# A fused decoder block: where ranking's query products, the key transposes and VectorE's work stand inside an HGRN head

**Profile.** The page is one execution under the profiler, slowest core; times in us unless marked ns, Lnnn a source line. Parts: engine busy times, 40 slices in busy tenths (PEclk is TensorE's granted clock), DMA queues, the critical chain, the costliest instruction groups (busy, mean ns, idle before and its releaser), DMA issues. The chain is left out here.

```text
span 5216.5 us, 51986 instructions
## 1 busy us (share of the span) xinstructions
PE 4269.0 (82%) x19476; PEld 2614.8 (50%) x19476; DVE 2548.0 (49%) x6173; ACT 665.6 (13%) x1420; POOL 2248.2 (43%) x2052
## 2 busy tenths in 40 slices
PE   8988987778989787899989887899998856666667
PEld 7866866655546465555446465555556522000000
DVE  2522026777533466744543367745553368445420
ACT  0112011112100111121210011122220000000000
POOL 0000001126655322377665322356665434777765
PEclk8989998889989887899999888899999976566689
DMA  4311434358889754689889855578889967999998
GB/s 144 109 44 38 153 131 140 120 173 280 324 323 366 294 200 172 219 322 328 308 318 371 316 200 201 203 277 306 311 300 341 351 209 251 388 408 405 408 384 348
DMA packets 370761, 1367.54 MB, mean 262 GB/s; under 512 B 41296, under 2 KB 45648, under 8 KB 363600
## 3 DMA queue, kind: packets, MB, share of 16 engines
q0 software_dynamic: 294912, 1073.87, 56.0%
q1 hardware_dynamic: 74448, 286.15, 15.2%
q10 hardware_dynamic: 1152, 4.19, 0.2%
HBM read 1359.85 MB, written 4.19 MB: 261 GB/s over the span
## 5 line engine op out<-in xcount | busy, mean ns | idle before, releaser
L434 PE MATMUL PS<-ARENA 128*128 128x256 f32 (+7 forms) x15184 | 3500.2, 467 | 853.8 <-DMA ARENA<-in_v,ARENA 429.7
L434 PEld LDWEIGHTS PS<-ARENA 128*128 128x128 f32 (+3 forms) x15184 | 2077.0, 179 | 2140.0 <-DMA ARENA<-in_v,ARENA 993.8
L1558 POOL DMA_INDIRECT ARENA<-in_u,ARENA x1024 | 1162.2, 1135 | 2469.3 <-DVE ARENA L1064 1353.1
L1064 DVE CUSTOM_DVE_ANT_0 ARENA<-ARENA 128x1024 f32<-128x1024 f32 x1024 | 1224.7, 1219 | 348.0 <-DMA ARENA<-in_u,ARENA 347.2
L1568 POOL DMA_INDIRECT ARENA<-in_v,ARENA x1024 | 1085.7, 1060 | 480.4 <-issue 264.8
L800 ACT ACTIVATE ARENA<-PS 128x256 f32<-128x256 f32 (+6 forms) x608 | 261.2, 442 | 2793.5 <-PE PS L434 2790.0
L1458 DVE TENSOR_REDUCE ARENA<-PS 128x1 f32<-128x144 f32 (+7 forms) x128 | 99.2, 775 | 633.7 <-PE PS L434 633.4
L1341 DVE SCALAR_TENSOR_TENSOR ARENA<-ARENA,PS 128x128 f32<-128x128 f32 x192 | 66.5, 346 | 304.6 <-PE PS L434 303.5
L434 PE MATMUL PS<-ARENA,ckvn 128*128 128x128 f32 (+1 forms) x1536 | 200.7, 279 | 9.9 <-ACT ARENA L959 9.2
L434 PE MATMUL PS<-krT,ARENA 64*128 64x512 f32 (+3 forms) x448 | 197.0, 520 | 0.0
L434 PE MATMUL PS<-ckvn,ARENA 128*128 128x512 f32 (+2 forms) x512 | 180.3, 473 | 7.0 <-ACT ARENA L800 5.9
(11 more groups left out here) (147 smaller groups left out, 1949.7 us busy)
## 6 DMA issues: line engine op xcount, KB each, us to landing
ARENA<-in_whg SPq DMA_DIRECT2D x144, 512.0 KB, 3.6
ARENA<-in_wmix SPq DMA_DIRECT2D x96, 512.0 KB, 5.8
ARENA<-in_wmix SPq DMA_DIRECT2D x32, 1024.0 KB, 6.2
ARENA<-in_wpq SPq DMA_DIRECT2D x64, 512.0 KB
ARENA<-in_wh SPq DMA_DIRECT2D x64, 448.0 KB, 4.9
ARENA<-in_wout SPq DMA_DIRECT2D x8, 2048.0 KB, 10.9
ARENA<-in_u,ARENA POOLq DMA_INDIRECT x1024, 6.6
ARENA<-in_v,ARENA POOLq DMA_INDIRECT x1024, 6.6
```

What stands on the lines that cost most here:

```text
L434: return pe.matmul(out, lhsT, rhs, start=start, stop=stop, skip_group_check=True)
L1064: dve.tensor_tensor_reduce(UR[slot], UR[slot], HB2[B // NB % 2][:, B % NB, :], 1.0, 0.0, ALU.mult, ALU.add, GA[B % 2][:, k:k + 1]).then_in ...
L1558: pool.indirect_dma_start(UR[n % NU], None, a["u"], bass.IndirectOffsetOnAxis(ap=EIDX2[part % 2][:, B % NB, k:k + 1], axis=0)).then_inc(go ...
```

**Timings so far.**

| | before |
| --- | --- |
| median of 3 runs | 5222.87 us |
| profiled execution, time | 5218.27 us |
| its span | 5216.5 us |
| TensorE busy | 4269.0 us (82%) |
| VectorE busy | 2548.0 us (49%) |
| GpSimd busy | 2248.2 us (43%) |
| ScalarE busy | 665.6 us (13%) |
| mean granted TensorE clock | 0.873 |
| HBM traffic over the span | 261 GB/s |

**Reference program.**

```python
def step(state, xs):                 # HGRN: the recurrence over chunks of 16 tokens
    qd, ks, iv, dec = xs
    o = jnp.einsum('bhck,bhkv->bhcv', qd, state)
    state = dec[..., None] * state + jnp.einsum('bhck,bhcv->bhkv', ks, iv)
    return state, o
...
    for l in range(DEPTH):
        proj = h @ w_in[l]
        hq, hf, hi, hg, cq, ckv, kr, ga, gb = jnp.split(proj, offsets, axis=-1)
        ya = hgrn2_branch(hq, hf, hi, hg, ...) @ w_proj_hgrn[l]
        yb = mla_branch(cq, ckv, kr, ...) @ w_proj_mla[l]
        mixed = (jax.nn.sigmoid(ga) * ya + jax.nn.sigmoid(gb) * yb) @ w_out[l]
        h = layer_norm(ALPHA * h + mixed, ...)
        ffn = peer_ffn(h, ...)
        h = layer_norm(ALPHA * h + ffn, ...)
...
def peer_ffn(h, w_query, sub_keys, u_table, v_table):
    q = (ht @ w_query).reshape(T, PEER_HEADS, 2, PEER_HALF)
    s = jnp.einsum('thpd,hpnd->thpn', q, sub_keys)
    s_top, i_top = lax.top_k(s, PEER_TOPK)
    cand = s_top[:, :, 0, :, None] + s_top[:, :, 1, None, :]
    best, sel = lax.top_k(cand.reshape(T, PEER_HEADS, PEER_TOPK * PEER_TOPK), PEER_TOPK)
    ...
        a = jnp.einsum('tkd,td->tk', jnp.take(u_table, eb, axis=0), xb)
        act = jax.nn.gelu(a) * gb
        return jnp.einsum('tk,tkd->td', act, jnp.take(v_table, eb, axis=0))
```

**Patch.** In TensorE's stream the 16 query products of a ranking head, issued in one block after step 1 before, become a generator. It is fed in between those of F and G, four matmuls a step from part 1 on (two in part 0, as before). The score products of ranking move from after step 5 to after the projection Q. The transposes of the next head's keys (`turn_keys`) move from the head's start to the end of the previous head. On VectorE the copy of the transposed keys (`turned_keys`) moves likewise, from the start of the head to the end of the previous one, ahead of the normalisation. The next head's chain of gates starts at step 2 (4 in part 0) instead of 5, `rank_on` takes 5 groups a step instead of 4 and 8 more after the steps, and the call that takes whatever is left of ranking (`rank_on(100)`) goes ahead of the normalisation instead of behind it. On ScalarE the sigmoid of F goes ahead of the evacuation of ranking's query products.

```diff
--- before.py
+++ after.py
@@ -511,8 +511,11 @@
                 pe.wait_ge(sem["wpq_in"], 32 * H + 32)
                 pe.wait_ge(sem["pse"], H)
                 for j in range(2):
-                    last = product(wide(2)[:, TOK * j:TOK * j + TOK], lambda kt: wpq[j][:, kt, :], lambda kt: HT[:, kt, :])
-                last.then_inc(sem["pq"], 1)
+                    for kt in range(KD):
+                        last = mm(wide(2)[:, TOK * j:TOK * j + TOK], wpq[j][:, kt, :], HT[:, kt, :], kt == 0, kt == KD - 1)
+                        if j and kt == KD - 1:
+                            last.then_inc(sem["pq"], 1)
+                        yield
 
             def rank_scores(H):
 
@@ -561,12 +564,14 @@
                     for _ in steps:
                         pass
 
-                def head(g, h, following):
+                def turn_keys(g):
                     pe.wait_ge(sem["ks32"], 2 * g + 2)
                     pe.wait_ge(sem["st"], g * NPAIR)
                     for b in range(NB):
                         last = pe.transpose(bank(5)[:, cols(b)], ks32[:, cols(b)], ident)
                     last.then_inc(sem["T"], 1)
+
+                def head(g, h, following):
                     pe.wait_ge(sem["ki"], g + 1)
                     pe.wait_ge(sem["qd16"], g + 1)
                     pe.wait_ge(sem["std"], g)
@@ -584,12 +589,15 @@
                     for b in range(NB):
                         mm(bank(6)[:, cols(b)], isb[:, cols(b)], sc[:, cols(b)], b == 0, True)
 
-                    more = iter(())
-                    if following:
-                        def both():
+                    def beside():
+                        if following:
                             yield from project(g + 1, "F")
+                        if part:
+                            yield from rank_queries(PH * (part - 1) + h)
+                        if following:
                             yield from project(g + 1, "G")
-                        more = both()
+
+                    more = beside()
                     pe.wait_ge(sem["qd32"], 2 * g + 2)
                     for p in range(NPAIR):
                         if p >= 2:
@@ -598,20 +606,19 @@
                         c = P * (p // 4)
                         u = bank(3 if p % 2 == 0 else 5)[:, 0:P]
                         mm(u, ksT[r:r + 32, c:c + P], isb[r:r + 32, c:c + P], True, True).then_inc(sem["St"], 1)
-                        next(more, None)
-                        next(more, None)
+                        for _ in range(4 if part else 2):
+                            next(more, None)
                         if p:
                             pe.wait_ge(sem["st"], g * NPAIR + p)
                         mm(bank(6)[:, 32 * p:32 * p + 32], Spp[p % 2] if p else S_all[:, h, :],
                            qd32[:, 32 * p:32 * p + 32], False, True).then_inc(sem["inter"], 1)
                         until(goal(part, "hgrn", (h + (p + 1) / 10) / HG))
-                        if part and p == 1:
-                            rank_queries(PH * (part - 1) + h)
-                        if part and p == 5:
-                            rank_scores(PH * (part - 1) + h)
                     all_of(more)
                     if following:
                         all_of(project(g + 1, "Q"))
+                        turn_keys(g + 1)
+                    if part:
+                        rank_scores(PH * (part - 1) + h)
                     until(goal(part, "hgrn", (h + 0.9) / HG))
                     pe.wait_ge(sem["sq"], g + 1)
                     mm(bank(4), ones, sqh, True, True).then_inc(sem["ms"], 1)
@@ -622,6 +629,7 @@
                 pe.wait_ge(sem["xt_in"], 16 * part + 16)
                 for name in "FGIQ":
                     all_of(project(HG * part, name))
+                turn_keys(HG * part)
                 for h in range(HG):
                     head(h + HG * part, h, h < HG - 1)
                 end_stage(pe, 5 * part)
@@ -786,7 +794,8 @@
 
             for h in range(PH):
                 H = PH * (PARTS - 1) + h
-                rank_queries(H)
+                for _ in rank_queries(H):
+                    pass
                 rank_scores(H)
                 for x in range(4):
                     until(goal(PARTS, "rank", (h - 1 + (x + 1) / 4) / PH))
@@ -890,11 +899,12 @@
                     H = PH * (part - 1)
                     if part and h >= 2:
                         softmax(H + h - 2)
-                    until(goal(part, "hgrn", (h + 0.3) / HG))
+                    until(goal(part, "hgrn", (h + 0.1) / HG))
+                    if following:
+                        forget(g + 1)
+                    until(goal(part, "hgrn", (h + 0.5) / HG))
                     if part:
                         rank_queries(H + h)
-                    if following:
-                        forget(g + 1)
                     until(goal(part, "hgrn", (h + 0.7) / HG))
                     if following:
                         gate(g + 1)
@@ -1321,10 +1331,12 @@
                     dve.wait_ge(sem["y"], g)
                     tt(t2, bank(1), sg2, ALU.mult).then_inc(sem["t2"], 1)
 
-                def head(g, h, following):
+                def turned_keys(g):
                     dve.wait_ge(sem["T"], g + 1)
                     dve.wait_ge(sem["inter"], g * NPAIR)
                     dve.tensor_copy(ksT, bank(5)).then_inc(sem["ksT"], 1)
+
+                def head(g, h, following):
                     dve.wait_ge(sem["M1"], g + 1)
                     tt(sc, bank(4), C[:, C_MA:C_MA + TOK], ALU.mult).then_inc(sem["sA"], 1)
                     dve.wait_ge(sem["M2"], g + 1)
@@ -1341,16 +1353,18 @@
                         stt(Spp[(p + 1) % 2] if p < NPAIR - 1 else S_all[:, h, :], Spp[p % 2] if p else S_all[:, h, :],
                             Dp[:, p:p + 1], bank(3 if p % 2 == 0 else 5)[:, 0:P], ALU.mult, ALU.add
                             ).then_inc(sem["st"], 1)
-                        if p == 5 and following:
+                        if p == (2 if part else 4) and following:
                             following_gates = chain(g + 1, h + 1)
-                        if p >= 5:
-                            next(following_gates, None)
-                        rank_on(4)
+                        next(following_gates, None)
+                        rank_on(5)
                         until(goal(part, "hgrn", (h + (p + 1) / 10) / HG))
                     all_of(following_gates)
+                    rank_on(8)
                     if following:
                         queries(g + 1)
+                        turned_keys(g + 1)
                     until(goal(part, "hgrn", (h + 0.9) / HG))
+                    rank_on(100)
                     dve.wait_ge(sem["std"], g + 1)
                     dve.reciprocal(rs, std).then_inc(sem["rs"], 1)
                     dve.wait_ge(sem["rs"], g + 1)
@@ -1360,12 +1374,12 @@
                     tt(YH[:, h, :], y1, t2, ALU.mult).then_inc(sem["y"], 1)
                     if following:
                         gate(g + 1)
-                    rank_on(100)
                     until(goal(part, "hgrn", (h + 1) / HG))
 
                 all_of(chain(HG * part, 0))
                 gate(HG * part)
                 queries(HG * part)
+                turned_keys(HG * part)
                 for h in range(HG):
                     head(h + HG * part, h, h < HG - 1)
                 end_stage(dve, 5 * part)
```

**Estimate beforehand.** Neither TensorE nor VectorE fills the HGRN stages; they wait for each other in turn. Three stages at some 52 us make 156 us, part 0 at most 5: 5223 - 160 = 5063 us, range 4990 to 5125.

**Outcome.** Run time went down by 2.9%.

The changed kernel took 5069.51 us (median of 4 runs, 5056.92 to 5078.66), the kernel before 5221.88 us beside it (4 runs, 5220.72 to 5225.14): a ratio of 0.9713, 95% interval 0.9689 to 0.9738, or about 152 us less.

What follows compares the result with a forecast made beforehand.

Steps and rivals of the forecast that it cites:

- The place and size of the gain: HGRN stages of parts 1 to 3: a head falls from 45 to about 38 us, some 52 us a stage, 156 us together.
- Part 0: Its HGRN stage, where TensorE is already busy 167 of 172 us, was to gain at most 5 us.
- VectorE's side: Per head in parts 1 to 3: 31 us of VectorE's own load plus about 4 to 5 us of remaining waits.
- TensorE's clock: HGRN stages of parts 1 to 3: without the gaps it rises from 0.83 to about 0.9.
- its load: TensorE's work per head in parts 1 to 3: 36 us at clock 0.83 becomes 33 us at about 0.9.
- the one on the keys: At a head's start TensorE idles for the transposed-key copy, 62.5 us a stage; turning and copying keys earlier removes this.
- two waits, each with its own remedy: TensorE's 77 us idle is met by earlier keys and ranking, VectorE's 83 us before state updates by four matmuls a step.
- Little VectorE work stands between the heads: Between heads, with keys copied earlier and ranking nearly finished within the steps, TensorE's waits shrink to a few us.
- the stages behind simply start earlier: Stages after the HGRN stages keep their length, so the gain of about 160 us reaches the kernel's end.
- The way to the other side: In parts 1 to 3 VectorE's step outlasts TensorE's: 10 us a head lost, 9 won, about 5245 us; slower: chance 0.04.

**Why the prediction was right, and which of its steps missed.**

The prediction was 5063 us with a range of 4990 to 5125 us; the kernel took 5069.51 us, against 5221.88 us before. The main cause of the measured gain lies in the HGRN stages of parts 1 to 3. VectorE stood empty for 7 to 10 us a head (part 2) while TensorE ran a block of 16 query products, and did the skipped ranking work at the head's end, where TensorE waited 9 us. Letting VectorE take 20 groups of ranking instead of 4 beside that block, with nothing else changed, brought the kernel from 5218.93 to 5100.2 us: 119 of the 152 us. In the three stretches from the first to the last state update of a stage, read from profiled executions, it gave 80.5 of the 149.1 us of the whole change, all of it idle time of TensorE (208.3 us before, 121.9 with this edit, 97.2 with the whole change).

The second part of the gain is TensorE's busy time for the same matmuls: 827.3 us in the three stretches before, 789.3 us with the change. It fell only where the query products were spread between other matmuls (787.1 to 807.3 us in four kernels); with the block kept it was 827.3 to 837.1 us in four kernels. The rest, about 25 us of idle time, goes with the other edits.

- The place and size of the gain were right. 52 us for each of three stages was predicted; the stretches shrank by 44.9, 52.8 and 51.4 us. A head was predicted at 38 us and takes 302 / 8 = 37.8 us in part 2. Part 0 was given at most 5 us and gained 0.4. The working fits less well than its result: 7 us a head for 8 heads are 56 us and not 52, and VectorE's side, 31 us of work and 4 to 5 us of waits, gives 36 us and not 38.
- TensorE's clock was put at about 0.9 without the gaps, and its load at 33 us a head; measured are 0.87 to 0.92 in the three stages and 270 / 8 = 33.8 us in part 2. The way there, busy time scaled by the mean granted clock (36 us x 0.83 / 0.9), does not hold by itself, so that the load came out is partly luck. These are part 2's stages before, with VectorE's 20 groups beside the block, and with the whole change (stretch, its length, busy us of TensorE, its weight loads, VectorE, ScalarE and GpSimd, granted clock, DMA share, GB/s):

```profile
1790.00:2145.00 355.00, 286.59 (x1436) 223.26 (x1436) 243.00 (x742) 52.32 (x86) 82.24 (x84) 0.84 0.55 191
1746.00:2072.00 326.00, 286.65 (x1441) 221.08 (x1439) 250.05 (x762) 54.73 (x88) 82.28 (x84) 0.87 0.61 212
1728.00:2030.00 302.00, 270.33 (x1443) 216.11 (x1443) 244.70 (x753) 53.34 (x88) 83.86 (x83) 0.92 0.65 223
```

  From the first row to the second the mean clock rises from 0.84 to 0.87 and the busy time stays, as only idle time goes; from the second to the third the busy time falls by 16 us. Shorter windows of the kernel before (stretch, TensorE busy us, granted clock, DMA share, GB/s) show what the clock does around one head's start:

```profile
1956.00:1959.00 3.00, 0.01 (x1) 1.00 0.78 250
1959.00:1962.00 3.00, 0.00 (x0) 0.75 0.75 269
1962.00:1965.00 3.00, 0.00 (x0) 0.50 0.01 5
...
1974.00:1977.00 3.00, 3.00 (x9) 0.50 0.01 3
1977.00:1980.00 3.00, 3.00 (x14) 0.91 0.33 94
```

  and of the kernel after:

```profile
1881.00:1884.00 3.00, 0.00 (x0) 0.64 0.86 300
1884.00:1887.00 3.00, 2.95 (x9) 0.50 0.68 202
1887.00:1890.00 3.00, 3.00 (x12) 0.72 0.52 186
1890.00:1893.00 3.00, 3.00 (x16) 1.00 0.00 0
```

  In the idle stretch the clock falls from 1.00 to 0.50, the lower of its two levels (2.4 and 1.2 GHz), and stays there while TensorE already works again. In these two heads the rows below 1.00 go from 1959 to 1980 us before and from 1881 to 1890 us after. The Trainium skill, "TensorE: Matmul & The Clock Gate", section "What's actually happening", says that the throttled state is the default and that activity releases it. These rows agree: the clock came back to 1.00 only after TensorE had worked again, from 1967.27 us before and from 1884.05 us after. Over the three stretches, in windows of 0.5 us, TensorE worked at the lower level for about 210 us before and 141 us after. If work at half the clock takes twice as long, this difference makes an estimated 34 of the 38 us of busy time. Why the kernels with the block work longer at the lower level, no run shows.
- The step that missed is the one on the keys. The prediction put turning and copying the keys earlier first among the reasons, since the trace put 62.5 us of waiting down to that copy. With the keys back at the head's start and all else as in the changed kernel, the stretches grow by 9.4 of the 149 us (the medians by 26 of 152). With only the 20 groups beside the block, the wait for the unmoved copy falls from 62.5 to 29.1 us. The wait belonged to the work ahead of the copy in VectorE's queue.
- The prediction treated VectorE's wait at the block and TensorE's wait at the head's end as two waits, each with its own remedy. The same run shows them as largely one: ranking work that VectorE did at the block, instead of at the head's end, halved TensorE's wait there.
- "Little VectorE work stands between the heads" was also wrong. In one head after, the last update starts at 1908.59 us and the masked scores are done at 1924.32 (1923.88 + 0.44), and VectorE is nearly never idle between. TensorE's wait was to shrink to a few us a head; it did, 29.4 / 8 = 3.7 us, but VectorE's waits, put at 4 to 5 us a head, are (302 - 245) / 8 = 7.1 us. The errors are small; VectorE's load of 31 us and 7.1 us of waits make the 38 us that the prediction gave to a head.
- That the place of ranking's remainder matters by itself, ahead of or behind the normalisation, was left open. With VectorE's ranking order changed alone (5 groups a step, 8 after the steps, the rest ahead of the normalisation) the kernel took 5186.46 us against 5218.93 us (ratio 0.9945), and where the wait for the copy fell to 29.6 us, 21.5 us of another wait appeared.
- That the stages behind simply start earlier held only nearly: 9.9 us of the stretches' gain came back outside them in the profiled execution. The part behind part 3's stretch took 1900.1 us instead of 1878.9, the parts between took less. No run settles whether this is the change; in the six other kernels measured the part behind lies between 1877.7 and 1891.5 us.
- The way to the other side, that VectorE's share of a step becomes the longer one and 10 us a head are lost, did not happen. TensorE waited for a state update for 1.9 us in part 2's stage.

How the gain divides is only partly settled, since the parts overlap. With one part of the change taken back, the stretches grow by 99.0 us (query products back in a block; up to 49 us of it may belong to the gate chain, which then has to start later), 51.5 us (VectorE's ranking order) and 9.4 us (keys). Put alone into the kernel before, the spread products, with ScalarE's new order, give 60.1 us and the ranking order 19.0 us. No run moved the gate chain, the keys or ScalarE's order alone in the kernel before.

**What to carry to other kernels.**

When two engines idle in turn and neither is full (here TensorE 75 and VectorE 110 of 360 us), look for the place where one of them runs a long block: what the other could have done in that time may be found later, in front of the next meeting of the two, as here. The releaser that a trace names is only the last instruction before the wait ended, here a copy of 0.42 us; read what stood ahead of it in its engine's queue, and where that engine was empty before. Before spreading a block over many steps, try to give the starved engine its work beside the block, which here was one number and more than half of the gain. Then count busy and idle time apart: filling the block took idle time away, and spreading it also made the same matmuls shorter. Count idle time on both engines, since reordering alone can rename a wait.

**What the runs showed of the hardware.**

A wait of TensorE can cost more than its length: after the idle stretch of 11.26 us, matmuls ran at half the clock from 1967.27 us until about 1977 us. After the idle stretch of 5.62 us in the changed kernel they did so from 1884.05 us until about 1889 us. The mean granted clock of a stage does not scale its busy time: it rose from 0.84 to 0.87 in part 2's stage while TensorE's busy time stayed at 286.6 us, when only idle time was taken away. A wait on several semaphores can stand in the trace as "issue": the 4.07 us ahead of the product at 1942.43 us ended with VectorE's line 1311, which the row does not name.
